# Roots by logarithm and exponential on ScalarE, and a 512-wide product in the feed-forward

**Profiler page.** The page is one execution under the profiler, slowest core; times in us unless marked ns, Lnnn a source line. Parts: engine busy times, 40 slices in busy tenths (PEclk is TensorE's granted clock), DMA queues, the critical chain, the costliest instruction groups (busy, mean ns, idle before and its releaser), DMA issues.

```text
span 1494.9 us, 23605 instructions
## 1 busy us (share of the span) xinstructions
PE 1361.7 (91%) x10389; PEld 1140.1 (76%) x10389; DVE 789.5 (53%) x1110; ACT 594.9 (40%) x743; POOL 14.7 (1%) x32
## 2 busy tenths in 40 slices
PE   8999999997777678677899999999999999999998
PEld 6898898744333334333789899999999989999986
DVE  6656877411111011100788887666467688865653
ACT  4554555311000000000546765543434586544433
POOL 0000000000000000000010000000001000000000
PEclk9999999998889888989999999999999999999999
DMA  9553458899999999999853445556536434555640
GB/s 310 186 174 114 146 177 349 336 427 427 427 427 427 427 426 426 427 426 424 296 190 114 170 155 184 170 171 223 199 115 197 168 121 162 170 194 181 230 170 28
DMA packets 117407, 377.13 MB, mean 252 GB/s; under 512 B 8216, under 2 KB 53624, under 8 KB 104760
## 3 DMA queue, kind: packets, MB, share of 16 engines
q1 hardware_dynamic: 115879, 371.52, 65.1%
q0 software_dynamic: 1424, 4.08, 1.1%
HBM read 372.42 MB, written 1.06 MB: 250 GB/s over the span
## 4 chain that ended last, share of the span: by engine, by line
PE 62%; DMA 21%; DVE 10%; ACT 4%; issue 1%; SPq 1%; POOL 0%; ACTq 0%; DVEq 0%
PE bank L656 29%; DMA ring<-in_w_exp_up 11%; PE bank L932 5%; PE bank L708 4%; PE bank L1303 4%; PE bank L1297 4%; DVE parts L1844 4%; PE bank L1105 3%; PE bank L678 3%; DMA tail_hn<-in_w_exp_up 3%; DMA SZ<-in_w_exp_up 3%; DMA ring<-in_w_exp_down 3%; PE bank L1135 2%; PE bank L1058 2%; DVE SQ L2020 1%
## 5 line engine op out<-in xcount | busy, mean ns | idle before, releaser
L1844 DVE TENSOR_TENSOR parts<-ring,parts 128x2048 fp32r<-128x2048 f32 x155 | 349.6, 2288 | 99.0 <-ACT parts L1393 98.2
L656 PE MATMUL bank<-hnr,parts 128*128 128x256 f32 x2784 | 339.4, 284 | 0.4 <-DVE parts L1844 0.4
L656 PEld LDWEIGHTS bank<-hnr,parts 128*128 128x128 f32 x2784 | 335.6, 192 | 1.8 <-DVE parts L1844 0.7
L1393 ACT ACTIVATE parts<-ring 128x2048 fp32r<-128x2048 f32 x152 | 282.4, 1905 | 94.8 <-PE bank L1303 29.2
L656 PE MATMUL bank<-SKr,parts 128*128 128x256 f32 x1824 | 226.8, 284 | 2.3 <-DVE parts L1844 2.2
L656 PEld LDWEIGHTS bank<-SKr,parts 128*128 128x128 f32 x1824 | 220.9, 192 | 4.0 <-DVE parts L1844 2.1
L1105 PE MATMUL bank<-ring,TMP 128*32 128x512 f32 x576 | 86.7, 756 | 47.1 <-DMA ring<-in_w_exp_up 47.1
L2244 DVE COPY KV<-bank 128x256 f32<-128x256 f32 x16 | 6.8, 425 | 217.8 <-PE bank L1085 217.8
L1105 PEld LDWEIGHTS bank<-ring,TMP 128*32 128x32 f32 x576 | 22.6, 134 | 104.2 <-issue 89.5
L1569 ACT ACTIVATE TMP<-bank 128x512 f32<-128x512 f32 x15 | 9.0, 597 | 158.9 <-PE bank L1058 158.9
L932 PE MATMUL bank<-Gr,parts 128*128 128x256 f32 x576 | 69.8, 283 | 2.2 <-DVE Gr L2027 2.2
(11 more groups left out here) (401 smaller groups left out, 1880.0 us busy)
## 6 DMA issues: line engine op xcount, KB each, us to landing
ring<-in_w_in SPq DMA_DIRECT2D x60, 1024.0 KB, 7.4
ring<-in_w_ffn_in SPq DMA_DIRECT2D x44, 1024.0 KB, 6.9
ring<-in_w_exp_gate SPq DMA_DIRECT2D x18, 2048.0 KB, 38.8
ring<-in_w_exp_up SPq DMA_DIRECT2D x18, 2048.0 KB, 43.4
ring<-in_w_exp_down SPq DMA_DIRECT2D x18, 2048.0 KB, 39.0
ring<-in_w_ffn_out SPq DMA_DIRECT2D x20, 1024.0 KB, 6.1
G<-in_w_exp_gate SPq DMA_DIRECT2D x7, 2048.0 KB, 38.7
SZ<-in_w_exp_up SPq DMA_DIRECT2D x7, 2048.0 KB, 44.4
```

Of the source, the lines that this page charges most:

```text
L656: m = mm(b(name)[:, T * half:T * half + T], part(chunk, ws)[:, k, P * mt:P * mt + P], src[xs][:, k, :], start=k == 0 and i == 0, stop=k == ...
L1393: A(parts[:, 2 * (r % 2), 2048 * i:2048 * i + 2048], ring[:, CHUNK[chunk][0], 2048 * i:2048 * i + 2048], ACT.Copy).then_inc(high_made, 1)
L1844: v.tensor_tensor(parts[:, 2 * (r % 2) + 1, at], ring[:, CHUNK[chunk][0], at], parts[:, 2 * (r % 2), at].bitcast(F32), ALU.subtract).then_ ...
```

**Timings so far.**

- median of 3 runs: 1500.06 us (1498.95 to 1500.63)
- profiled execution: 1496.68 us
- its span in the profile: 1494.9 us
- TensorE busy: 1361.7 us (91%), 10389 products
- VectorE busy: 789.5 us (53%), 1110 instructions
- ScalarE busy: 594.9 us (40%), 743 instructions
- mean granted clock of TensorE: 0.967 of full

**Computes.**

```python
# first block: x += mixer(rmsnorm(x));  x += memory_attention(rmsnorm(x));  x += hier_moe(rmsnorm(x))
#   mixer: gated linear attention and block attention; hier_moe: 32 experts, two per token
def rms_norm(x, g):
    xf = x.astype(jnp.float32)
    y = xf * lax.rsqrt(jnp.mean(xf * xf, axis=-1, keepdims=True) + NORM_EPS)
    return (y * g.astype(jnp.float32)).astype(x.dtype)

# second block, twice: h = rms_norm(x); proj = h @ w_in; differential attention (softmax, 4 heads)
#   and stick-breaking attention (log-sigmoids, 8 heads), sigmoid gates, merged @ w_out, and then
    h2 = rms_norm(x, g_ffn)
    gate, up = jnp.split(h2 @ w_ffn_in, 2, axis=-1)          # 1024 x 5632
    return x + (jax.nn.silu(gate) * up) @ w_ffn_out          # 2816 x 1024
# and a final rms_norm
```

**Modification.** Every root of a norm is now made by ScalarE alone: a logarithm and then an exponential of minus half of it, from one table set that holds both; the set is loaded by name, and the sigmoid and silu tables are loaded ahead of their use. VectorE's reciprocals after roots are gone. In feed-forward chunks 1 to 10 of each layer, each output tile of 128 features has a bank of its own: the high weight meets the high and the low input in one 512-wide product (halves side by side in the bank), the low weight meets the high input in a 256-wide product onto the first half. ScalarE copies the second half out, VectorE adds the two halves and scales the gate by the root as an operation of its own. The last two tiles of the first layer's down projection are split into parts like the others, where they were full-precision products. Cross attention waits for its second query bank later, and five small products are added near the start.

```diff
-            s += [f"fg{j}", f"fu{j}"]
+            s += [f"fg{j}{half}" for half in "ab"] + [f"fu{j}{half}" for half in "ab"] if j else ["fg0", "fu0"]
...
+        low_sums, up_sum = view(SQ, 0, 4, T), view(SQ, 1280, 2, T)
...
+            def wide_tile(chunk, name, mt):
+
+                room(pe, name)
+                for k in range(KT):
+                    ready(chunk, k)
+                    mm(b(name)[:, :].rearrange("p (s n) -> p s n", s=2), part(chunk, 0)[:, k, P * mt:P * mt + P], hnr[:, :, k, :],
+                       start=k == 0, stop=k == KT - 1, skip_group_check=True)
+                    m = mm(b(name)[:, 0:T], part(chunk, 1)[:, k, P * mt:P * mt + P], hnr[:, 0, k, :],
+                           start=False, stop=k == KT - 1, skip_group_check=True)
+                fin(m, name)
...
-                    split_f(f"ffn{j}{x}", hn_parts, [f"fg{j}{x}", f"fu{j}{x}"])
+                    for mt in range(4):
+                        wide_tile(f"ffn{j}{x}", f"{('fg', 'fu')[mt // 2]}{j}{'ab'[mt % 2]}{x}", mt)
...
-                pe.wait_ge(tail_landed, 16 * (l + 1))
-                pe.wait_ge(hid_scaled, 11 * (l + 1))
+                pe.wait_ge(tail_split, 1)
+                pe.wait_ge(hid_split, 11 * (l + 1))
                 for mt in range(8):
                     for kk in range(2):
-                        m = mm(b(f"fo{mt // 2}{x}")[:, T * (mt % 2):T * (mt % 2) + T], tail_w[:, kk, P * mt:P * mt + P],
-                               hid_raw[10 % 3][:, kk, :], start=False, stop=kk == 1, skip_group_check=True)
+                        for ws, xs in PASSES:
+                            m = mm(b(f"fo{mt // 2}{x}")[:, T * (mt % 2):T * (mt % 2) + T], tail_first[ws][:, kk, P * mt:P * mt + P],
+                                   hid_parts[xs][:, 20 + kk, :], start=False, stop=kk == 1 and (ws, xs) == PASSES[2],
+                                   skip_group_check=True)
...
+            def logs_and_exps():
+                act.preload_act_table_set("natural_log_exp_and_others")
+
+            def inverse_root(dst, src, bias, scale):
+                link(A(dst, src, ACT.Ln, bias=bias, scale=scale))
+                return A(dst, dst, ACT.Exp, scale=-0.5)
+
+            logs_and_exps()
...
-                freed(A(to, b(name)[:, 0:T], ACT.Sqrt, bias=eps2_col if name == "n_attn.0" else eps_col, scale=1.0 / D), name)
+                made = inverse_root(to, b(name)[:, 0:T], eps2_col if name == "n_attn.0" else eps_col, 1.0 / D)
+                freed(made, name)
...
-                    freed(A(hroot[:, 2 * i:2 * i + 2, :], b(name)[:, :].rearrange("p (a b) -> p a b", b=T), ACT.Sqrt,
-                            bias=eps_col, scale=1.0 / P), name)
+                    freed(inverse_root(hroot[:, 2 * i:2 * i + 2, :], b(name)[:, :].rearrange("p (a b) -> p a b", b=T),
+                                       eps_col, 1.0 / P), name)
...
+                act.preload_act_table(ACT.Sigmoid)
                 gate_sigmoid("ga3" + x, ga, 0)
                 second_highs("bo3" + x, 3)
                 high("proj_sb" + x)
                 gate_sigmoid("gb3" + x, gb, 8)
+                logs_and_exps()
...
+                act.preload_act_table(ACT.Silu)
+                def low_sum(j, mt):
+
+                    name = f"{('fg', 'fu')[mt // 2]}{j}{'ab'[mt % 2]}{x}"
+                    full(act, name)
+                    if j > 1:
+                        emptied(act, f"{('fg', 'fu')[mt // 2]}{j - 1}{'ab'[mt % 2]}{x}")
+                    A(low_sums[:, mt, :], b(name)[:, T:2 * T], ACT.Copy).then_inc(low_sum_out, 1)
+
+                def hid_highs(j):
+
                     act.wait_ge(hid_scaled, 11 * l + j + 1)
                     A(two(hid_parts[0], j), hid_raw[j % 3], ACT.Copy).then_inc(hid_high, 1)
-                    high(SPLIT[SPLIT.index(f"ffn{j}{x}") + 2])
+
+                for j in range(11):
+                    if j == 0:
+                        emptied(act, "fg0" + x)
+                    else:
+                        after_next = SPLIT[SPLIT.index(f"ffn{j}{x}") + 1]
+                        if j > 1:
+                            low_sum(j - 1, 3)
+                        high(after_next, [0])
+                        low_sum(j, 0)
+                        high(after_next, [1])
+                        hid_highs(j - 1)
+                        low_sum(j, 1)
+                        low_sum(j, 2)
+                        act.wait_ge(gate_rooted, 10 * l + j)
+                    A(hid_raw[j % 3], hid_raw[j % 3], ACT.Silu).then_inc(hid_silu, 1)
                     if l + 1 == LAYERS and j == TURN_AT - 1:
                         full(act, f"xt3{x}")
                         for i in range(4):
                             freed(A(x_last[:, HALF * i:HALF * i + HALF], b(f"xt{i}{x}")[:, :], ACT.Copy), f"xt{i}{x}")
+                low_sum(10, 3)
+                high("down1" + x)
+                hid_highs(10)
+                logs_and_exps()
                 for c in range(5 if l + 1 < LAYERS else 3):
                     if c < 4:
                         high(SPLIT[SPLIT.index(f"down{c}{x}") + 2])
+                    if c == 0 and l == 0:
+                        act.wait_ge(tail_landed, 16)
+                        full(act, f"fu10b{x}")
+                        A(tail_first[0], tail_w, ACT.Copy).then_inc(tail_high, 1)
...
-                link(v.reciprocal(root, root))
...
-                link(v.reciprocal(hroot[:, h, :], hroot[:, h, :]))
...
-                link(v.reciprocal(ffn_root, ffn_root))
                 by_root = over_tiles(ffn_root)
-                for j in range(11):
-
-                    take_scaled(f"fg{j}{x}", hid_raw[j % 3], by_root)
-                    dve.wait_ge(hid_silu, 11 * l + j + 1)
-                    take_scaled(f"fu{j}{x}", hid_raw[j % 3], hid_raw[j % 3])
-                    emptied(dve, f"fu{j}{x}")
+                def whole_sum(j, mt, dst):
+
+                    name = f"{('fg', 'fu')[mt // 2]}{j}{'ab'[mt % 2]}{x}"
+                    dve.wait_ge(low_sum_out, 40 * l + 4 * (j - 1) + mt + 1)
+                    freed(v.tensor_tensor(dst[:, mt % 2, :], b(name)[:, 0:T], low_sums[:, mt, :], ALU.add), name)
+
+                def hid_root(j):
+
                     v.tensor_tensor(hid_raw[j % 3], hid_raw[j % 3], by_root, ALU.mult).then_inc(hid_scaled, 1)
+
+                def hid_low(j):
+
                     dve.wait_ge(hid_high, 11 * l + j + 1)
                     v.tensor_tensor(two(hid_parts[1], j), hid_raw[j % 3], two(hid_parts[0], j).bitcast(F32), ALU.subtract).then_inc(hid_split, 1)
-                    low(SPLIT[SPLIT.index(f"ffn{j}{x}") + 2])
+
+                def up_last(j):
+
+                    whole_sum(j, 3, up_sum)
+                    emptied(dve, f"fu{j}b{x}")
+                    dve.wait_ge(hid_silu, 11 * l + j + 1)
+                    link(v.tensor_tensor(hid_raw[j % 3], hid_raw[j % 3], up_sum, ALU.mult))
+                    hid_root(j)
+
+                take_scaled("fg0" + x, hid_raw[0], by_root)
+                dve.wait_ge(hid_silu, 11 * l + 1)
+                take_scaled("fu0" + x, hid_raw[0], hid_raw[0])
+                emptied(dve, "fu0" + x)
+                hid_root(0)
+                for j in range(1, 11):
+                    after_next = SPLIT[SPLIT.index(f"ffn{j}{x}") + 1]
+                    if j > 1:
+                        up_last(j - 1)
+                    low(after_next, [0])
+                    whole_sum(j, 0, hid_raw[j % 3])
+                    low(after_next, [1])
+                    hid_low(j - 1)
+                    whole_sum(j, 1, hid_raw[j % 3])
+                    emptied(dve, f"fg{j}a{x}")
+                    emptied(dve, f"fg{j}b{x}")
+                    v.tensor_tensor(hid_raw[j % 3], hid_raw[j % 3], by_root, ALU.mult).then_inc(gate_rooted, 1)
+                    whole_sum(j, 2, up_sum)
+                up_last(10)
+                low("down1" + x)
+                hid_low(10)
                 for c in range(5 if l + 1 < LAYERS else 3):
                     if c < 4:
                         low(SPLIT[SPLIT.index(f"down{c}{x}") + 2])
-            dve.wait_ge(tail_high, 1)
+                    if c == 0 and l == 0:
+                        dve.wait_ge(tail_high, 1)
+                        v.tensor_tensor(tail_first[1], tail_w, tail_first[0].bitcast(F32), ALU.subtract).then_inc(tail_split, 1)
```

More of the change, by code:

```diff
@@ L185 @@
                  ("proj_sb", "pb3"), ("out0", "ou1"), ("out1", "ou3")]
-                + [(f"ffn{j}", f"fu{j}") for j in range(11)] + [(f"down{j}", "fo3") for j in range(5)])
+                + [(f"ffn{j}", f"fu{j}b" if j else "fu0") for j in range(11)] + [(f"down{j}", "fo3") for j in range(5)])
 RAW = 2
@@ L357, in build @@
                       for which in range(2)]
+        tail_first = [hnr[:, which, :, :].rearrange("p k n -> p (k n)").rearrange("p (k n) -> p k n", k=2) for which in range(2)]
         gain_row = tail_hn[:, 2048:3072]
@@ L375, in build @@
```

(73 more changed lines are left out.)

**Predicted.** TensorE was taken to bound the stages the change touches. Savings of 8.4 (wide products), 1.1 (last tiles) and 9 us (roots) were summed to 18.5 us, giving 1481.5 us, 8 times in 10 within 1473 to 1489 us.

**Outcome.** The edit saved 1.7% of the run time.

The changed kernel takes 1475.18 us (median of 4 runs, 1474.13 to 1476.23), the kernel before 1500.35 us in the same comparison: ratio 0.9832, 95% interval 0.9815 to 0.9849, or 25.2 us less. The profiled executions, 1496.68 and 1474.18 us, have spans of 1494.9 and 1472.4 us, 22.5 us apart. Those 22.5 us can be placed by stage; the other 2.7 us of the medians lie in executions without a trace.

The account below looks back on a forecast made before the run.

Parts of the forecast that it names:

- the attention stretches: Three attention stretches with head norms: about 2.5 us less expected from each by removing reciprocals and table loads.
- the roots elsewhere: Roots at the start, in cross attention and at the end: 2 us less expected.
- A wide and a narrow product: Feed-forward chunks, 32 pairs in each of 20: 347 ns in place of 360 ns, 8.4 us less.
- The added work of VectorE and ScalarE: Changed feed-forward chunks: about 9.0 us of VectorE per 11.1 us period and four short ScalarE copies should fit behind TensorE.
- The strongest way to slower: Feed-forward chunks: longer hand-offs make each 12.5 us, not 11.5; kernel ends at 1510 us; any slower outcome had 0.04.
- The last two tiles of the first layer's down projection: First layer's end: 32 full-precision products in 6.91 us become 48 narrow ones in 5.8 us, 1.1 us less.
- a slack hidden between products: Attention stretches: some unpriced TensorE waiting beyond the 4.4 and 2.6 us of idle time read from the profile.
- Reciprocals and table loads act together there: Attention stretches: VectorE reciprocals of 1.75 us and ScalarE table loads of 1.28 us both put those engines on the chain.
- an expert stage of unchanged length: Experts: their weight stream starts earlier with what precedes it and keeps its length.

**Why the prediction was right, and which of its terms were not.**

The prediction was 1481.5 us within 1473 to 1489 us, from 1500.06; the kernel takes 1475.18 us. Direction and range held. The gain was 25.2 us where the sum had 18.5. The sum itself slips by 0.5 us: three times 2.5 and 2 make 9.5 us and not 9, so its terms add up to 19.0 us. Against the 22.5 us that the traces place, the attention stretches gave 5.3 us more than their term, the roots elsewhere and all stages not named 2 us less, and the other terms held within 0.1 us each; 2.7 us of the medians lie in executions without a trace.

The main cause of the outcome: TensorE's work had waited in three attention stretches for a ring of ScalarE and VectorE, in which each reciprocal held VectorE for 1.75 us and each table load ScalarE for 1.28 us. The three stretches gave 12.8 us. The reciprocals and the loads put back together, in the changed kernel, cost 14.2 us (1489.4 us), more than half of the gain of 25.2. The width of the product is second: with three narrow products in place of a wide and a narrow one the kernel took 1481.4 us, 6.2 us more.

- *A wide and a narrow product take 347 ns where three narrow ones take 360, 8.4 us in 20 chunks.* Right. The two feed-forward inputs went from 121.81 and 123.56 us to 117.55 and 119.32 us, 8.50 us together, and with the narrow products back they were at 121.81 and 123.56 again. The pieces of the chain give 226.8 ns for 512 columns and 120.0 for 256: 256 more columns cost 106.8 ns, what 256 columns take at the granted clock of 1.00, which is 2.4 GHz; what is left, 13.3 ns, is paid per product with its weight load. One in three is saved. The Trainium skill, page "TensorE: Matmul & The Clock Gate", section "Back-to-back issue gap", gives the isolated gap as N / 2.4 + 2.5 ns and says that in a stream with weight loads the spacing is set by both operations. By 2.5 ns alone 640 products fewer would be worth 1.6 us, an estimate from that page; the trace has 13.3 ns and 8.5 us.
- *The added work of VectorE and ScalarE fits behind TensorE.* Right. The estimate was 9.0 us of VectorE in a chunk of 11.1; the ten changed chunks of layer 0 took 110.93 us with VectorE busy for 86.35 (8.6 in a chunk) and TensorE for all of it. The strongest way to slower, chunks of 12.5 us from longer hand-offs, did not come: the chunks took 11.09 us each, which is 32 times the 347 ns of a wide and a narrow product, so nothing of a stall is left in that stage.
- *The last two tiles of the first layer's down projection, as 48 narrow products in place of 32 full-precision ones, save 1.1 us.* Right: 6.91 to 5.76 us.
- *Each of three attention stretches gives about 2.5 us.* This is the term that was mis-sized: they gave 5.38, 3.72 and 3.73 us, 12.8 for 7.5. The prediction read 4.4 us of idle time of TensorE in the first stretch and 2.6 us in the second, from windows that leave out parts of them; the whole stretches have 5.24, 2.88 and 2.89 us. It took little more than half of the idle time in the first, and named a slack hidden between products without giving it a price. TensorE is left with 0.8 us of idle time in the first stretch and none in the others, and its busy time falls by 0.8 to 1.0 us in each with the same number of products or one more, so the gain was more than the idle time in all three. That this part of the busy time was waiting is inferred; no run isolates it.
- *Reciprocals and table loads act together there.* Right, and the runs give the shares. With the reciprocals alone back the three stretches grew by 4.2, 0.5 and 0.5 us (kernel 1480.8 us); with the table loads alone back by 2.4, 2.4 and 2.1 us (1482.7 us); with both by 6.8, 4.1 and 3.9 us (1489.4 us). In the first block the reciprocals weigh more; in the second the loads, ten in a stretch before and one after. The Trainium skill, page "ScalarE: Activation LUTs", section "Table sets: the hidden batching unit", says that one set, the natural-log-and-exp one, holds both functions and that calls should be batched by set; the trace agrees, as in the changed kernel the logarithms and exponentials of a stretch ran without a load between them. The kernel before called the logarithm and the exponential in turns and had a load at each change between them; with the set loaded by name the loads between them are gone.
- *2 us from roots elsewhere, and an expert stage of unchanged length.* Off. The start gave 1.7 us, but five products were added there too and the granted clock of its first 30 us rose from 0.94 to 1.00, so the share of the roots is not known. The way to the experts gave 1.0 us and what follows them 0.4. Against that the expert stage grew from 442.3 to 443.8 us, layer 1's start lost 1.5 us, with a wait of 1.39 us for the transfer that swaps the keys' halves, and the end 0.2 us; the net is nil. What made the expert stage longer was not isolated. It is no chance of one execution: from its first product to the first copy behind it, it took 441.6 us before and 443.0 to 443.6 us in the traces of all five kernels with the change, also where reciprocals and loads were both back.

Of the 25.2 us, the runs account for 20.4 (14.2 and 6.2, each a difference of medians and good to about 1 us) and the traces put 1.2 on the last tiles; the remaining 3.6 us were not split further by a run.

**What to carry to other kernels.**

Where two engines hand work back and forth and feed a third, look for what stands in that ring and does no useful arithmetic: a table load between two functions that share a set, a reciprocal that an exponent could absorb. In the three stretches here the removal gave 5.4, 3.7 and 3.7 us for 5.2, 2.9 and 2.9 us of idle time of the third engine: close to all of it or more, not a fraction. Test the parts both singly and together, because each can look cheap while the other is gone (here 0.5 and 2.4 us alone, 4.1 together). A wider product was worth the fixed part per product, read from the pace of long runs of both widths in the chain, in a stage where the engines that put the halves together had room.

**What the runs showed of the hardware.**

- A reload of the table set that is already loaded cost ScalarE the same as a change of set: nine such loads, put into one stretch, took 11.5 us, 1283 ns each, and the load of the sigmoid's set there took 1283 ns too.
- A table load between two functions held ScalarE up for its own length and 0.02 us. Its timeline in the kernel before (start, us, what) has the operations on both sides right against it:

```profile
809.88 0.49 ACT L1661 ACTIVATE tail_hn<-bank 128x384 f32<-128x384 f32 x1
810.38 1.28 ACT L1662 ACT_TABLE_LOAD   x1
811.67 0.53 ACT L1662 ACTIVATE TMP<-TMP 128x384 f32<-128x384 f32 x1
```

The Trainium skill, page "ScalarE: Activation LUTs", section "What ACT_TABLE_LOAD costs", gives about 1283 ns for the load, which the trace bears out, and a drain of about 1380 ns beside it, 2.66 us in all for a change of set; here 1.30 us lie between the end of one operation and the start of the next, and the measurement decides.

- A logarithm and an exponential of 128x512 on ScalarE took 0.68 and 0.63 us in the stretch after; VectorE's reciprocal of half as many elements took 1.75 us.
